# Turning the residual and gated chunks on VectorE instead of TensorE

## The diff under test

The turns of `res` move from TensorE to VectorE, for all sixteen chunks. VectorE's transpose turns 32x32 blocks, so a chunk takes 16 instructions, each of 32 partitions by 256 elements, reading `res` in SBUF and writing `tp[0]` in PSUM: 8 beside piece 0 and 8 beside piece 1 of the next chunk, in VectorE's program after the splits of pieces 3 and 4. What follows is put one or two pieces later: ScalarE's part from beside piece 1 to beside piece 2, VectorE's low part from 1 to 3, the mean square from 2 to 3, the spread from 3 to 4. TensorE keeps a wait for `res_ready`.

```diff
+            def turn_res(units):
+                for n in units:
+                    for b in (2 * (n % 2), 2 * (n % 2) + 1):
+                        a = n // 2
+                        last = nc.vector.transpose(
+                            tp[0][b * Q:(b + 1) * Q, :].rearrange("p (k r q t) -> p k r q t", k=TC, r=RT, q=4)[:, :, :, a],
+                            res[a * Q:(a + 1) * Q, :, :].rearrange("p r (k q c) -> p k r q c", k=TC, q=4)[:, :, :, b])
+                return last
+
+            def turn_residual(which, m, p, seen):
+                if p == 0:
+                    dve.wait_ge(res_ready[which], seen)
+                    turn_res((0, 1, 2, 3))
+                if p == 1:
+                    turn_res((4, 5, 6, 7)).then_inc(n_turned[m], 1)
...
 # ScalarE, every stage
-                        if p == 1:
+                        if p == 2:
                             norm_chunk(m, c - 1)
...
 # VectorE, residual_rest
                         ahead(base, c, PD, p)
-                        if p == 1:
+                        turn_residual(which, m, p, c)
+                        if p == 3:
                             gained_low(m, c - 1, c)
...
 # VectorE, ffn_up
                     ahead(AT_UP[layer], 0, PD, p)
-                    if p == 1:
+                    turn_residual(2 * layer, m, p, ND)
+                    if p == 3:
                         gained_low(m, ND - 1, ND)
-                    if p == 2:
                         mean_square(m, ND)
-                    if p == 3:
+                    if p == 4:
                         rstd_spread(layer)
...
 # VectorE, gMLP
+            def turn_y(p, seen):
+                if p == 0:
+                    dve.wait_ge(y_ready, seen)
+                    turn_res((0, 1, 2, 3))
+                if p == 1:
+                    turn_res((4, 5, 6, 7)).then_inc(y_turned, 1)
...
-                    if p == 0:
+                    turn_y(p, c)
+                    if p == 2:
                         ws_mask(c)
-                    if p == 1:
+                    if p == 3:
                         y_low(c - 1)
...
 # TensorE, residual_rest
                     for p in range(PD):
                         piece(base, c, PD, p, c, p * KP, KD, hi, lo)
-                        if p == 1:
-
-                            pe.wait_ge(res_ready[which], c)
-                            turn(tp[0], res).then_inc(n_turned[m], 1)
+                    pe.wait_ge(res_ready[which], c)
...
 # TensorE, ffn_up (down stage and gMLP alike)
                     if p == 1:
                         pe.wait_ge(res_ready[which], ND)
-                        turn(tp[0], res).then_inc(n_turned[m], 1)
```

More of the change, by code:

```diff
@@ L26, in hybrid_trunk @@
     P = 128
+    Q = 32
     S, D = x.shape
@@ L546, in _ @@
                         hidden_high(0, NF - 1)
-                    if t == 1 and it > 0:
+                    if t == 2 and it > 0:
                         norm_chunk(2, 2 * it - 1)
-                    if t == PF + 1:
+                    if t == PF + 2:
                         norm_chunk(2, 2 * it)
@@ L587, in u_chunk @@
                     ahead(AT_GMI + ND * PD, c, PD, p)
-                    if p == 1 and carried:
+                    if p == 2 and carried:
                         y_high(c - 1)
@@ L862, in _ @@
                         hidden_low(0, NF - 1)
-                    elif t % PF == 1:
+                    if c:
+                        turn_residual(1, 2, t % PF, c + 1)
+                    if t % PF == 3 and c:
                         gained_low(2, c - 1, c)
@@ L878, in _ @@
                 ahead(AT_GMI, 0, PD, p)
-                if p == 1:
+                turn_residual(1, 2, p, ND + 1)
+                if p == 3:
                     gained_low(2, ND - 1, ND)
-                if p == 2:
                     mean_square(2, ND)
@@ L951, in _ @@
                 ahead(AT_GMO, 0, PD, p)
-                if p == 1:
+                turn_y(p, ND)
+                if p == 3:
                     y_low(ND - 1)
@@ L1167, in _, with residual_rest @@
                         scores(g, i)
-            def residual_rest(which, m, base, hi, lo):
+            def residual_rest(which, base, hi, lo):
                 with pe.Fori(1, ND) as c:
@@ L1172, in residual_rest @@
                         piece(base, c, PD, p, c, p * KP, KD, hi, lo)
-                        if p == 1:
-                            pe.wait_ge(res_ready[which], c)
-                            turn(tp[0], res).then_inc(n_turned[m], 1)
+                    pe.wait_ge(res_ready[which], c)
             pe.wait_ge(v_out, ND)
-            residual_rest(0, 1, AT_SBO, hid_hi, hid_lo)
+            residual_rest(0, AT_SBO, hid_hi, hid_lo)
             def turned_piece(base, it, per, p, banks):
@@ L1240, in _ @@
                         pe.wait_ge(res_ready[1], it * 2 + t // PF + 1)
-                        turn(tp[0], res).then_inc(n_turned[2], 1)
             for p in range(PD):
@@ L1271, in u_chunk @@
                     piece(AT_GMI + ND * PD, c, PD, p, c, p * KP, KD, xT_hi, xT_lo)
-                    if p == 1 and carried:
-                        pe.wait_ge(y_ready, c)
-                        turn(tp[0], res).then_inc(y_turned, 1)
                     if p == 6:
@@ L1294, in _ @@
                 piece(AT_GMO, 0, PD, p, 0, p * KP, KD, hid_hi, hid_lo)
-                if p == 1:
-                    pe.wait_ge(y_ready, ND)
-                    turn(tp[0], res).then_inc(y_turned, 1)
             pe.wait_ge(gelu_ready, 2 * ND)
-            residual_rest(2, 3, AT_GMO, hid_hi, hid_lo)
+            residual_rest(2, AT_GMO, hid_hi, hid_lo)
             ffn_up(1, 2)
```

## The program it belongs to

```
def swiglu_ffn(h, w_gate_up, w_down):
    gate, up = jnp.split(h @ w_gate_up, 2, axis=-1)
    return (jax.nn.silu(gate) * up) @ w_down

# layer 0
h = h + stick_breaking_mixer(rmsnorm(h, sb_norm), w_qkv, w_o)
h = h + swiglu_ffn(rmsnorm(h, ffn_norm[0]), ...)
# layer 1: in the mixer, u * mixed is (256, 2048)
u, v = jnp.split(gelu(rmsnorm(h, gm_norm) @ w_in), 2, axis=-1)
h = h + (u * (ws_masked @ layernorm(v) + b_s)) @ w_o
h = h + swiglu_ffn(rmsnorm(h, ffn_norm[1]), ...)
out = rmsnorm(h, final_norm)
```

## Where the time went without the edit

| what | value |
|---|---|
| time, median of 3 runs | 2159.73 us (2159.62 to 2161.22) |
| profiled execution, its own time | 2160.21 us |
| its span in the profile | 2158.5 us |
| TensorE busy | 2144.3 us (99%) |
| VectorE busy | 1211.9 us (56%) |
| ScalarE busy | 1062.1 us (49%) |
| GpSimd busy | 15.9 us (1%) |
| TensorE in the chain that ended last | 99% |
| turns of `res` on TensorE (L1032) | 128 instructions of 128x128 |
| L636, low part of a piece, VectorE | mean 1223 ns |
| L343, high part of a piece, ScalarE | mean 1060 ns |
| one piece in the output product (start of L343 to the next) | 2.72 us |
| one piece in the FFN's up stage (the same) | 2.81 us |
| GpSimd's power, L315, one | 1.62 us |
| granted TensorE clock | 0.998 |

### Its profile

How to read it: one execution, slowest core, us unless ns; L and a number is a source line. 1 busy time by engine, 2 the same in 40 slices (tenths; PEclk the granted TensorE clock), 3 DMA queues, 4 the chain that set the end, 5 groups by cost and what they waited for, 6 DMA issues and landing times.

```text
span 2158.5 us, 30354 instructions
## 1 busy us (share of the span) xinstructions
PE 2144.3 (99%) x10993; PEld 1824.8 (85%) x10993; DVE 1211.9 (56%) x1216; ACT 1062.1 (49%) x1212; POOL 15.9 (1%) x29
## 2 busy tenths in 40 slices
PE   9999999999999999999999999999999999999998
PEld 7888888888888888888888888888888888888886
DVE  5556565555655556544445565555655656554444
ACT  5555555554545545444445444454545555544443
POOL 1000000000000000000000000000000000000000
PEclk9999999999999999999999999999999999999999
DMA  7555545566566565655556665556565666655554
GB/s 259 181 168 164 178 152 174 177 194 186 172 197 185 183 188 173 202 188 195 191 189 205 186 197 176 186 180 197 177 201 178 200 188 187 192 193 193 191 193 146
DMA packets 207128, 402.43 MB, mean 186 GB/s; under 512 B 12305, under 2 KB 12897, under 8 KB 206689
## 3 DMA queue, kind: packets, MB, share of 16 engines
q1 hardware_dynamic: 206352, 398.51, 58.2%
q0 software_dynamic: 688, 3.18, 0.4%
q10 hardware_dynamic: 32, 0.01, 0.0%
HBM read 399.55 MB, written 2.10 MB: 186 GB/s over the span
## 4 chain that ended last, share of the span: by engine, by line
PE 99%; DVE 0%; issue 0%; ACT 0%; POOLq 0%; POOL 0%; DVEq 0%; ACTq 0%
PE acc L1022 17%; PE acc L1024 17%; PE acc L1023 17%; PE tp L1191 15%; PE acc L1191 15%; PE tp L1193 8%; PE acc L1193 8%; PE tp L1032 1%; PE tp L1281 0%; PE tp L1088 0%; PE tp L1078 0%; PE tp L1101 0%; PE tp L1079 0%; PE tp L1080 0%; PE tp L1102 0%
## 5 line engine op out<-in xcount | busy, mean ns | idle before, releaser
L636 DVE TENSOR_TENSOR w_lo<-raw,w_hi 128x1024 fp32r<-128x1024 f32 x751 | 910.2, 1223 | 702.2 <-ACT w_hi L343 701.5
L343 ACT ACTIVATE w_hi<-raw 128x1024 fp32r<-128x1024 f32 x751 | 790.3, 1060 | 797.9 <-PE acc L1024 426.8
L1191 PE MATMUL acc<-xT,w_hi 128*128 128x512 f32 x1408 | 524.6, 395 | 0.0
L1191 PE MATMUL tp<-xT,w_hi 128*128 128x512 f32 x1408 | 524.3, 395 | 0.0
L1193 PE MATMUL tp<-xT,w_lo 128*128 128x256 f32 x1408 | 394.8, 280 | 0.0
L1193 PE MATMUL acc<-xT,w_lo 128*128 128x256 f32 x1408 | 394.8, 280 | 0.0
L1022 PE MATMUL acc<-w_hi,hid_hi 128*128 128x512 f32 x944 | 368.5, 390 | 0.9 <-DVE hid_lo L711 0.9
L1024 PE MATMUL acc<-w_hi,hid_lo 128*128 128x512 f32 x944 | 367.5, 389 | 0.0
L1023 PE MATMUL acc<-w_lo,hid_hi 128*128 128x512 f32 x944 | 367.3, 389 | 0.0
L1191 PEld LDWEIGHTS tp<-xT,w_hi 128*128 128x128 f32 x1408 | 263.9, 187 | 61.9
L1191 PEld LDWEIGHTS acc<-xT,w_hi 128*128 128x128 f32 x1408 | 264.0, 187 | 61.7
(11 more groups left out here) (144 smaller groups left out, 855.7 us busy)
## 6 DMA issues: line engine op xcount, KB each, us to landing
raw<-in_ffn_w_gate_up SPq DMA_DIRECT2D x352, 512.0 KB, 4.3
raw<-in_ffn_w_down SPq DMA_DIRECT2D x176, 512.0 KB, 3.8
raw<-in_sb_w_qkv SPq DMA_DIRECT2D x95, 512.0 KB, 4.3
raw<-in_gm_w_in SPq DMA_DIRECT2D x64, 512.0 KB, 4.4
raw<-in_sb_w_o SPq DMA_DIRECT2D x32, 512.0 KB, 4.0
raw<-in_gm_w_o SPq DMA_DIRECT2D x32, 512.0 KB, 4.1
h<-in_x SPq DMA_DIRECT2D x3, 512.0 KB, 9.4
gain_bc<-in_gm_v_norm POOLq DMA_DIRECT2D x1, 1024.0 KB, 7.9
```

Of the source, the lines that this page charges most:

```text
L343: nc.scalar.activation(w_hi[:, p % RING], raw[:, p % RING], ACT.Copy).then_inc(hi_ready, 1)
L636: nc.vector.tensor_tensor(w_lo[:, p % RING], raw[:, p % RING], w_hi[:, p % RING].bitcast(f32), ALU.subtract).then_inc(lo_ready, 1)
L1191: nc.tensor.matmul(dst, w_hi[:, p % RING, k, ns], xT[:, kt].rearrange("p v t -> p (v t)"), start=(kt == 0), stop=False)
```

## Timing with the edit

New time over old: 1.0117, so slower.

| | before | after |
|---|---|---|
| median (runs) | 2160.43 us (4) | 2185.85 us (4: 2181.05 to 2189.52) |
| ratio, 95% interval | 1 | 1.0117 (1.0098 to 1.0135) |
| profiled execution, its span | 2160.21, 2158.5 us | 2189.52, 2187.8 us |
| VectorE busy | 1211.9 us | 1325.5 us |
| TensorE's waits for `w_lo`, the spread and `xT` | 0.4 us | 30.8 us |

The change made the kernel 1.2% slower. Two later executions of the kernel before lasted 4359 and 5555 us, far from all its others; why stayed open, and they are in no ratio here.

The account below looks back on a forecast made before the run. The prediction took TensorE, busy 99% of the span, to bound the kernel. From 2159.7 us it took 14.2 for the removed turns and added 9.5 of waits in first chunks: 2155 us, range 2148 to 2182.

Parts of the forecast that it names:

- TensorE bounds the kernel and a turn costs it 0.89 us, 14.2 us in all: Whole kernel: TensorE is busy 99% of the span, so removing its sixteen turns of 0.89 us saves 14.2 us.
- Eight transposes take 3.1 us, about 0.40 us from one to the next: VectorE, each half turn: eight instructions of 256 elements take 3.1 us, spaced as in a row of four in 1.66 us.
- Ordinary chunks hide the turn, with 0.1 us to spare: Ordinary chunks: piece 6's low part is ready just before TensorE needs it, with about 0.1 us spare in the output products.
- the sum had only the waits: Whole kernel: 2159.7 less 14.2 for the turns plus 9.5 for TensorE's waits in the stages' first chunks gives 2155 us.
- The first chunks wait 4 us for the spread: First chunks of next stages: TensorE waits some 4 us, twice, and about 1.5 us in the gMLP's: 9.5 us.
- The way to the other side: VectorE's turns: at 0.50 us per float32 block instruction, chunks stall and time is about 2179 us; slower by over 0.2%: 0.28.

## Afterwards

### Why the prediction was wrong

The prediction was 2155 us (2148 to 2182), faster; measured were 2185.85 us, 1.2% slower. The main cause: eight transposes take 3.74 us on VectorE instead of the 3.1 that were forecast, and a chunk needs two such eights one after the other. So ScalarE's block behind them, and with it both parts (high and low) of the next chunk's weight piece 6, come too late for TensorE after nearly every turned chunk: it waited 14 times for the low part of a weight piece, 19.2 us in all, where it had not waited before. With half of the transposes left out the kernel took 2148.9 us and no such wait was left; with all of them, but each writing to the 32 partitions that it reads, eight took 2.87 us, three such waits were left (1.4 us) and the kernel took 2159.2; with all transposes as in the change, but ScalarE's copy and squares put behind its rounding of piece 6, it took 2155.7.

One thing is needed to read the times: each of the two long up loops of the FFN holds one of two paces, 8.6 us apart, for reasons that stayed open. Where "equal paces" is said, this is taken out; at equal paces the change costs 29.3 us.

- *TensorE bounds the kernel and a turn costs it 0.89 us, 14.2 us in all.* Right. With half of the transposes left out, at equal paces, an ordinary chunk after the first FFN lasted 59.84 us instead of 60.73, so 0.89 less, and the span was 10.9 us below the kernel before. The rest of the 14.2 went mainly into a start that was 1.2 us later (the first sum at 335.83 instead of 334.64) and the waits for the row of 1/rms, 1.5 us.
- *Eight transposes take 3.1 us, about 0.40 us from one to the next.* This step failed. They took 3.74 us, 0.47 apart. By its own step of 0.40 us eight already come to 3.2 us, which alone would have used up the 0.1 us to spare. The price came from four low parts of xT of the same 256 elements, each 0.476 us long but only 0.395 apart, since each starts before its forerunner has ended. A transpose is no longer (0.457 us), but in the change none of them overlaps. When every transpose wrote to the quadrant (32 partitions) that it read, four in a row kept their quadrant and started 0.32 to 0.37 us apart, though each lasted 0.40 or more; only at the step to the next quadrant did one wait for the end of the one before. The Trainium skill has the rule ("VectorE: DVE Perf Modes", "Two Vector instructions with no wait between them"): an instruction is held until all earlier ones have finished when its input or output starts in another quadrant than the last one read from, or written to, in the same memory. The measured 2.87 against 3.73 us agrees. In the change every output lies in another quadrant than the last. Copies in place of the transposes, with the same operands, came 0.435 us apart at 0.425 us each, without overlap too: turning a block is a small part of the price.
- *Ordinary chunks hide the turn, with 0.1 us to spare.* Wrong by the step above. Two halves 0.6 us longer each put the chain some 1.3 us behind, and the wait after the FFN is 1.1 us. A margin of 0.1 us on an estimate of 6 us was no margin. With copies, 0.5 us shorter per turn, the wait fell by 0.5.
- *What lateness costs: the sum had only the waits.* The lower clock that followed them had no term and added 7.3 us. The weights' loads, which wait for the low parts, are late after each wait: past the start ScalarE waited 33 times for weights still in flight, before the change once. In the stages with 8 pieces per chunk the next turn so starts late as well (1395.30 to 1398.34, 3.0 us after its sum, against 1035.03 to 1037.42, 2.4 us, in the stage with 22), and the wait there is up to 2.1 us against 1.1. This link to the shorter stages is read from the trace and not isolated by a run.
- *The first chunks wait 4 us for the spread (the row of 1/rms), twice, and 1.5 us in the gMLP.* Nearly right: 4.9 us twice and 1.7 us. The two stretches with the spread cost 14 us with the clock: with the two turns ahead of the up loops given back to TensorE, these stages took 7.2 and 6.8 us less.
- *The way to the other side.* The rival named the right mechanism at 0.50 us per transpose and put it at 2179 us; at 0.47 us the kernel came out higher, for the clock and the longer waits of the 8-piece stages.
- *The later places themselves* cost nothing: with them kept and the turns on TensorE, 2160.1 us.

### What to carry to other kernels

Work taken off the bounding engine is free only if the whole chain behind it, through every engine's fixed order, still ends before its deadline; compute that margin with the error of each term, and if it is a tenth of a microsecond, count it as missed. Price small VectorE instructions by the distance from one to the next in a row with the same pattern of partitions, not by a neighbour that keeps its partitions. When a late engine shows idle time just ahead of the late instruction, look for what stands in front of it on the engine that it waits for: moving 2.1 us of ScalarE's bookkeeping behind the urgent rounding gave back some 26 us at equal paces. That kernel was then still some 3 us slower than the one before, for the waits that it kept (5.8 us for the spread, 5.4 after the gated chunks).

### What the hardware showed unasked

- The FFN's up loops have two steady paces at the same full clock, with no wait: 45.23 and 44.37 us per iteration (512 and 521 matmuls in 90 us). In all eight traces a loop has its pace from the first iteration and keeps it through all ten, 8.6 us per loop. Single runs of one changed kernel differed by 11 to 19 us in five of the six, which fits one or two loops at the other pace in the main and is as much as the effects under study; medians of few runs can't be compared without it.
- Waits of TensorE of 1.0 and 1.9 us within 6 us (in the change, from 371 and 375) brought a stretch at the lower clock; single waits of 1.4 us, 25 us apart, didn't. A single wait of 1.9 us brought it twice, in the kernel with two turns given back to TensorE (waits that ended at 376.9 and 1405.5), and three times not (in the change at 1413.3 and 1437.4, with copies at 375.6). What decides between them stayed open.
- The first product matmul after a wait for `w_lo` is followed by a step of 0.33 to 0.35 us instead of 0.23, in all 14 such waits of the change.
